# Identity products on TensorE during the wait behind an expert stage, in a two-layer streaming encoder

**Trace summary.** The page is one execution under the profiler, slowest core; times in us unless marked ns, Lnnn a source line. Parts: engine busy times, 40 slices in busy tenths (PEclk is TensorE's granted clock), DMA queues, the critical chain, the costliest instruction groups (busy, mean ns, idle before and its releaser), DMA issues.

```text
span 1600.3 us, 20932 instructions
## 1 busy us (share of the span) xinstructions
PE 1434.2 (90%) x6898; PEld 754.5 (47%) x6898; DVE 582.0 (36%) x1173; ACT 269.4 (17%) x654; POOL 96.8 (6%) x133
## 2 busy tenths in 40 slices
PE   7999997998899999966979999979979999977588
PEld 3786456554344444323447854555543444323244
DVE  5095864345111011105611958553451111000156
ACT  2101343212100010000221023431121101000012
POOL 1100001000000000003000000010000000000110
PEclk9999998999999999997989999989999999999889
DMA  8532011353499889994032321013433899999911
GB/s 289 218 119 97 11 43 57 132 183 131 189 381 388 341 333 394 427 419 183 1 122 70 116 82 52 2 68 150 187 112 138 301 329 357 427 427 426 335 71 51
DMA packets 81957, 326.42 MB, mean 204 GB/s; under 512 B 12668, under 2 KB 15156, under 8 KB 56540
## 3 DMA queue, kind: packets, MB, share of 16 engines
q1 hardware_dynamic: 67636, 278.53, 45.4%
q0 software_dynamic: 9136, 29.16, 4.9%
q10 hardware_dynamic: 5112, 17.80, 2.8%
HBM read 429.25 MB, written 30.19 MB: 287 GB/s over the span
## 4 chain that ended last, share of the span: by engine, by line
PE 48%; issue 35%; DMA 8%; DVE 4%; POOL 2%; ACT 1%; DVEq 1%; SPq 1%; ACTq 0%; POOLq 0%
PE psum L1243 18%; PE psum L1270 9%; PE psum L1115 7%; DMA region<-in_w_exp_up_dram 5%; PE psum L1304 4%; PE psum L1244 2%; PE psum L1224 1%; PE psum L1143 1%; PE psum L1069 1%; DMA bias_sample_rows<-bias_rows 1%; PE psum L1100 1%; POOL rr L732 1%; PE psum L1271 1%; ACT xT L1515 1%; PE psum L837 1%
## 5 line engine op out<-in xcount | busy, mean ns | idle before, releaser
L1243 PE MATMUL psum<-ring,xT 128*64 128x512 f32 x800 | 357.7, 599 | 30.1 <-ACT xT L1515 10.9
L1244 PE MATMUL psum<-region,xT 128*64 128x512 f32 x800 | 358.7, 601 | 0.0
L1243 PEld LDWEIGHTS psum<-ring,xT 128*64 128x64 f32 x800 | 107.8, 138 | 234.4 <-issue 234.4
L1270 PE MATMUL psum<-ring,region 128*64 128x512 f32 x400 | 176.7, 593 | 12.4 <-issue 6.0
L1271 PE MATMUL psum<-region 128*64 128x512 f32 x400 | 177.0, 593 | 0.0
L892 PE MATMUL psum<-xT,ring 128*128 128x272 f32 x768 | 176.5, 393 | 0.0
L892 PEld LDWEIGHTS psum<-xT,ring 128*128 128x128 f32 x768 | 145.8, 190 | 30.1
L2047 DVE COPY region<-psum 128x512 f32<-128x512 f32 x25 | 17.3, 691 | 351.0 <-PE psum L1271 351.0
L951 PE MATMUL psum<-ring,xT 128*128 128x512 f32 (+1 forms) x288 | 135.9, 616 | 7.3 <-DVE region L1703 7.2
L1304 PE MATMUL psum<-ring,xT 128*128 128x512 f32 x256 | 115.3, 608 | 1.5 <-issue 1.5
L1270 PEld LDWEIGHTS psum<-ring,region 128*64 128x64 f32 x400 | 54.1, 137 | 116.7 <-issue 116.7
(11 more groups left out here) (263 smaller groups left out, 1498.4 us busy)
## 6 DMA issues: line engine op xcount, KB each, us to landing
region<-in_w_exp_gate_dram SPq DMA_DIRECT2D x54, 1024.0 KB
ring<-in_w_exp_gate_dram SPq DMA_DIRECT2D x54, 1024.0 KB
region<-in_w_exp_up_dram SPq DMA_DIRECT2D x54, 1024.0 KB
ring<-in_w_exp_up_dram SPq DMA_DIRECT2D x54, 1024.0 KB
ring<-in_w_exp_down_dram SPq DMA_DIRECT2D x54, 1024.0 KB
region<-in_w_exp_down_dram SPq DMA_DIRECT2D x54, 1024.0 KB
ring<-in_w_in_dram SPq DMA_DIRECT2D x24, 1024.0 KB, 8.6
expert_results<-region ACTq DMA_DIRECT2D x25, 512.0 KB, 7.9
```

Source lines behind the costliest of these rows:

```text
L1243: pe.matmul(bank[b][front, :], xeT[:, kc, front], ring[:, BLOCK_SLOT[u], kc % 4, :], start=kc == 0, stop=kc == KC - 1)
L1244: m = pe.matmul(bank[b][last, :], xeT[:, kc, last], back[:, UNIT_ROOM[u], kc % 4, :], start=kc == 0, stop=kc == KC - 1)
L1270: pe.matmul(bank[5 + half][front, :], hT[:, 2 * n + q, front], ring[:, BLOCK_SLOT[u], 2 * q + half, :], start=n + q == 0, stop=n + q == 2)
```

**Starting point.**

- measured, median of 3: 1602.93 us (1602.1 to 1605.95)
- the profiled execution's own time: 1602.15 us
- its span: 1600.3 us
- mean granted TensorE clock: 0.962
- PE busy: 1434.2 us, 90%
- DVE busy: 582.0 us, 36%
- ACT busy: 269.4 us, 17%
- POOL busy: 96.8 us, 6%
- idle of PE ahead of the transposes of L837: 51.4 us

**Reference program.**

```python
def channel_block(x, mix, p_l, ...):
    x = layer_norm(ALPHA * x + mix, ln1_g, ln1_b)
    f = moe(x, ...)          # 16 experts, two per token
    x = layer_norm(ALPHA * x + f, ln2_g, ln2_b)
    return x + jax.nn.sigmoid(x @ w_ple_gate + b_ple_gate) * (p_l @ w_ple_proj)
```

**Patch.** TensorE gets 27 products of the 128x128 identity with itself, written to PSUM bank 3, whose contents nobody reads at this point. They stand in each layer between the end of the expert stage and the transposes of tile 0, in four bursts. The first burst starts when the first gathered half of tile 0 has landed, the second when its other half has, the third when VectorE has added both, and the fourth when GpSimd has returned the root of tile 0's norm. Nothing else is altered.

```diff
                 down(mid)
                 pe.wait_ge(ye_done, 2 * (base + mid + 1) + 1)
 
+                def stay_busy(n):
+
+                    for _ in range(n):
+                        pe.matmul(bank[3][:, 0:P], ident[:], ident[:], start=True, stop=True)
+
+                pe.wait_ge(yg_full[0][0], 16 * (2 * l + 1))
+                stay_busy(10)
+                pe.wait_ge(yg_full[0][1], 16 * (2 * l + 1))
+                stay_busy(5)
+                pe.wait_ge(yg_used, TILES * l + 1)
+                stay_busy(8)
+                pe.wait_ge(root_got, root_no(l, ("ln2", 0)) + 1)
+                stay_busy(4)
 
                 turn_tile(l, "x2", x2_ready, 0)
```

**Outcome.** Change in run time: -0.21%.

Over 20 runs of each, the changed kernel took 1601.22 us (1598.23 to 1604.14) and the kernel before, in the runs beside it, 1604.41 us (1600.54 to 1608.45). The ratio is 0.9979, with a 95% interval of 0.9971 to 0.9987: 3.4 us saved, between 2.1 and 4.7 us. The profiled execution took 1601.15 us, with a span of 1599.3 us and a mean granted clock of 0.963. PE is busy for 1454.1 us, 19.9 us more than before; the products fill 17.2 us of it.

The account below looks back on a forecast made before the run. The prediction took TensorE to set the pace from tile 0's transposes on. A gain of 5.4 us minus about 0.7 us for the burst gave 4.7 us saved and 1598.2 us, range 1596.0 to 1601.5 us.

Parts of the forecast that it names:

- That the saving holds behind the stretch: At tile 1's transposes: tile 1 wanted at 743.3 us, still after its values are ready at 742.26, so everything behind moves.
- The size of the saving per layer: From tile 0's transposes to tile 1's: 8.65 us at full clock instead of 11.37 and 11.29, 2.7 us saved.
- Its three terms: Behind tile 0's arrival at full clock: transposes 1.04 us, copy about 0.7 us, and 16 records of 0.43 us.
- The rise of the clock: In the wait before tile 0: clock full after some 6 us of work, before tile 0 arrives.
- The cost of the burst: Ahead of tile 0's transposes: burst ends perhaps 0.3 to 0.8 us late in layer 0; about 0.7 us lost.
- The rival: In the wait: products don't raise the clock, 27 last some 13 us, kernel takes 1606 us; chance of slower 0.04.

Follow-up runs that it names:

- the wide products: The changed kernel with its 27 products replaced by six of 512 columns and three of 128; 1601.76 us against 1604.58, ratio 0.9980.

**Why the prediction was right in its direction and range, and which terms it missed.**

**The main cause.** TensorE idles for some 23 us behind each expert stage, its clock falls to 0.50 (1.2 GHz), and it did the first tile's 8 transposes (1.94 us instead of 1.04) and the first 3.5 us of the gate product behind them at that clock. The identity products run in that idle time, and the clock is at 1.00 when tile 0 arrives. From tile 0's transposes to tile 1's it takes 8.82 us in each layer instead of 11.37 and 11.29 us, 5.0 us less in both together. With the four waits kept and the products taken out the kernel took 1604.11 us beside 1603.62 us for the one before, and the stretch 11.60 and 11.88 us: the products are the cause, not the waits. The full clock is worth 5.0 us, but the kernel saved only 3.4 us, since a store that tile 0 waits for became 2.3 us slower.

**That the saving holds behind the stretch was right.** The prediction said that TensorE sets the pace from here, since tile 1 is ready 3.7 us before TensorE asks for it. After the change tile 1 is ready at 744.09 us and wanted at 745.19 us, so it still never waits.

**The size of the saving per layer** was put at 2.7 us, from 8.65 us at full clock; it was 2.55 and 2.47 us, from 8.82 us. (Its three terms add up to 8.62 us.) The missing 0.2 us are the pause behind the transposes (0.8 us for the 0.7 us forecast), the transposes (1.09 for 1.04 us) and the 16 records behind them (6.94 for 6.88 us). The rise of the clock, put at some 6 us after work starts, came 3.9 us after it in layer 0 and 5.8 us in layer 1, so the clock was full before tile 0 arrived, as the prediction had it.

**The cost of the burst was mis-sized.** The prediction gave a product 0.5 us at the low clock and up to 0.29 us at the high one, by a group's busy time with its tails, and had the burst end 0.3 to 0.8 us late in layer 0, with about 0.7 us lost in all. By those prices its 12 and 15 products would end 10.4 us after their start, some 1.6 us late, so its figure does not follow from them. A product took 0.40 and 0.20 us; the burst ended 0.2 us before tile 0 was ready in layer 0 and about 1 us before it in layer 1. The term is 0 in this trace. With 54 products in each layer the transposes started 5.5 and 5.0 us late and the kernel took 1610.49 us, so the term was of the right kind: what does not fit into the wait is paid in full.

**The step that was missing is the store.** The prediction took the chain that brings tile 0 (store of the last results, gather, add, norm) as untouched. Its first link grew: from the store's issue to the first gather it took 8.07 and 8.28 us instead of 7.04 and 7.04 us, 2.3 us in all. In those stretches a 16 KB packet of the instruction queue moves among the data, and in the kernel before it moves later. In the changed kernel it moves at 716 to 717 us and 1509 to 1510 us, in the kernel before at 737 and 1530 us. The packet's time is 0.8% of 16 engines over 8.3 us, that is 1.06 us of one engine; the stretch grew by 1.03 us in layer 0 and 1.24 us in layer 1. That the packet stands in the way of a piece of the store on one engine would give this size, but no view shows the engine. With the products in place and only the program's lie shifted (148 idle instructions at the start of TensorE's program) the packet left the stretch, and the store took 7.08 and 7.04 us. With the two late bursts alone, 12 products in each layer, it took 7.01 and 7.00 us too, the stretch behind it 8.81 and 8.82 us, and the kernel 1597.32 us beside 1603.62: the 5 us gain without that loss in the trace, and 5.9 us measured (3.5 to 8.2). The Trainium skill, in Runtime: NRT & Kernel Launch, Instruction fetch mechanics, says that an engine's instructions come in blocks of 16 KiB, 256 instructions, and that crossing into the next costs little as it is mostly hidden. The size agrees with the packet seen here; the cost was hidden from TensorE, which idled, but not from the store. Over the eight traces of this case, the store took 7.79 to 8.28 us to the gather in the eight stretches with the packet, and 7.00 to 7.08 us in the eight without it.

**The sum.** Predicted were 5.4 us gained and 0.7 us lost, 4.7 us net; the trace shows 5.0 gained and 2.3 lost, 2.8 us net, and 3.4 us were measured (ratio 0.9979, 0.9971 to 0.9987). The 1598.2 us forecast became 1601.22 us, within the range of 1596.0 to 1601.5 us but at its edge; the kernel before also took 1604.41 us in the runs beside it, 1.5 us more than the 1602.93 us from which the forecast was counted. The loss that was forecast did not occur, and another, three times as large, did. That the time still fell into the range is in part luck: the 4.7 us forecast lies at the far end of the measured 2.1 to 4.7 us.

**The rival** that the products would not raise the clock did not come about. Its 1606 us did not follow from its own delays either: 4 and 2 us on top of 1602.93 us are 1608.9 us, and at the 0.40 us measured for the low clock 27 products take 10.8 us, not 13. A share of it lives on: in two traces of kernels with a burst, the clock fell again around tile 0's transposes in layer 1, where the tile comes later and TensorE idles 1.5 to 1.6 us behind the last burst. There the stretch took 10.31 us (transposes in place of products) and 11.57 us (the shifted program). It held up in the traces of the changed kernel, of the late bursts and of the wide products, with 1.08, 1.52 and 0.91 us of idle time there. The 1.52 us of the late bursts and the 1.52 us of the shifted program are the same, and the clock held in one and fell in the other, so that idle time does not decide alone. The shifted program had idled 0.64 us more ahead of its last burst. How often it falls with the change as it stands is open, since one trace of it exists.

**What stays open**: why instructions behind the first wait pull the fetch forward. Nine products, six of them of 512 columns, in place of the 27 did it as well (8.14 and 7.79 us, 1601.76 us), and the waits alone did not. That TensorE's sequencer takes in instructions behind a wait before the wait is over would explain it, but no run isolates that.

**What to carry to other kernels.**

Where an engine with a clock gate idles for long and then starts a stage that it bounds, compare the first operations of the stage with the same ones later in it (1.94 against 1.04 us here): the difference is what a warm-up in the wait can give. Start it only as early as the clock needs (12 products from 5.2 and 6.5 us ahead gave the whole gain in the one trace of them, 27 no more; the clock rose 0.2 us before it was needed, so 5 us is no safe lead), keep the gap to the real work short, and keep the burst shorter than the wait. Then look at the transfers in that wait: added instructions also move the moments at which the program itself is fetched, and a transfer that ends the wait can pay for it (2.3 of the 5.0 us here).

**What the runs showed of the hardware.**

- The granted clock rose 3.1 to 6.0 us after the first instruction of a burst, in twelve bursts of six kernels, and 6.0 to 7.2 us after the restart of the kernels without one, whose first work is 8 transposes and then a pause of some 0.7 us.
- A burst of transposes alone raises the clock as products do: 4.8 and 4.7 us after its start.
- Where one 16 KB packet of the instruction queue moved during a 512 KB store, among weight loads, the store landed after 7.0 to 7.5 us (eight stretches); where it did not, after 6.2 to 6.3 us (eight stretches).
- 148 increments of a semaphore at the start of TensorE's program delayed its first product by 15.4 us although it had 7.97 us of idle time there: they are not free filler.
